# Starting the split weights and the stationary operands at multiples of 1,024 bytes of a partition

## What was changed

Four small buffers (ident, stat, b_rt, g_mix) are declared ahead of raw, three others (root_g, cw, ctl) ahead of hidT. Pads of 176, 96 and 168 floats stand ahead of hT, of the early and late mixer buffers, and of hidT; an unused buffer of 2,048 bytes goes. By the declared sizes raw, w_hi, w_lo, w_more, hT, cT, bT, hidT and xg then all begin at multiples of 1,024. The instructions are the same.

```diff
+PAD, PAD_MIX, PAD_E = 176, 96, 168
...
+        ident = sb("ident", [P, P])
+        stat = sb("stat", [P, 6, 4, T])
+        b_rt = sb("b_rt", [P, NR])
+        g_mix = sb("g_mix", [P, KD])
         raw = sb("raw", [P, RAW, HALF])
         w_hi = sb("w_hi", [P, SPLIT, HALF], F32R)
         w_lo = sb("w_lo", [P, SPLIT, HALF], F32R)
         xs = sb("xs", [P, T, D])
-        ident = sb("ident", [P, P])
...
-        g_mix = sb("g_mix", [P, KD])
...
-        b_rt = sb("b_rt", [P, NR])
-        stat = sb("stat", [P, 6, 4, T])
         neg_half = sb("neg_half", [P, T])
+        sb("to_a_kilobyte", [P, PAD])
         mix = ExitStack()
         hT_hi = sb("hT_hi", [P, KD, SEQ], F32R, mix)
...
         rinv = sb("rinv", [P, T * HEADS], F32, mix)
+        sb("mix_to_a_kilobyte", [P, PAD_MIX], F32, mix)
         early = ExitStack()
...
         comb = sb("comb", [P, NG + 1, EPG + 1])
-        sb("unused", [P, 512])
+        root_g = sb("root_g", [P, 1])
+        cw = sb("cw", [P, T, EPG + 1])
+        ctl = sb("ctl", [P, 2], I32)
+        sb("experts_to_a_kilobyte", [P, PAD_E])
         hidT_hi = sb("hidT_hi", [P, 2, 2, P], F32R)
         hidT_lo = sb("hidT_lo", [P, 2, 2, P], F32R)
         xf = sb("xf", [P, T, KD, P])
-        root_g = sb("root_g", [P, 1])
         y_hi = sb("y_hi", [P, D], F32R)
         y_lo = sb("y_lo", [P, D], F32R)
-        cw = sb("cw", [P, T, EPG + 1])
-        ctl = sb("ctl", [P, 2], I32)
```

## The computation

```python
h = rmsnorm(x, norm_mix)
(c_q, c_kv, k_r, sg_u, sg_v, cb, cc, ch, ga, gb, gc) = split_cols(h @ w_in, IN_SIZES)
y_a = mla_branch(c_q, c_kv, k_r, ...) @ w_a_out
y_b = spatial_gating_branch(sg_u, sg_v, ...) @ w_b_out
y_c = short_conv_branch(cb, cc, ch, conv_w) @ w_c_out
merged = sigmoid(ga) * y_a + sigmoid(gb) * y_b + sigmoid(gc) * y_c
x = x + merged @ w_o
h = rmsnorm(x, norm_ffn)
# hier_moe: group top-1, expert top-2, then for each expert e
gu = t @ w_gate_up[e]                               # 1024 -> 512
y = (silu(gu[:, :256]) * gu[:, 256:]) @ w_down[e]   # 256 -> 1024
out = out + combine[:, e:e + 1] * y
# and a last rmsnorm of x + out
```

## Baseline

| | |
|---|---|
| Time, median of 3 runs | 572.43 us (572.4 to 572.62) |
| Time of the profiled execution | 574.26 us, span 572.5 us |
| TensorE matmul (PE) busy | 545.9 us, 95% of the span |
| TensorE weight load (PEld) busy | 461.3 us, 81% |
| VectorE (DVE) busy | 421.3 us, 74% |
| ScalarE (ACT) busy | 340.1 us, 59% |
| Chain that ended last | PE 91%, of which line 1182 82% |
| Read from HBM | 142.01 MB, 250 GB/s over the span |

### Profiler output for the unedited kernel

How to read it: one execution, slowest core, us unless ns; L and a number is a source line. 1 busy time by engine, 2 the same in 40 slices (tenths; PEclk the granted TensorE clock), 3 DMA queues, 4 the chain that set the end, 5 groups by cost and what they waited for, 6 DMA issues and landing times.

```text
span 572.5 us, 6769 instructions
## 1 busy us (share of the span) xinstructions
PE 545.9 (95%) x2735; PEld 461.3 (81%) x2735; DVE 421.3 (74%) x435; ACT 340.1 (59%) x337; POOL 32.7 (6%) x62
## 2 busy tenths in 40 slices
PE   2999999999999999988999999999999999999992
PEld 2999898888888888877888888888888888888881
DVE  3684577766546565678788978898788887788855
ACT  6543736844543434325777767777577776677743
POOL 5332000000000000120000000000000000000002
PEclk9999999999999999977999999999999999999997
DMA  8987644644354554572899987999979999799201
GB/s 294 344 306 226 212 161 144 209 158 121 128 162 179 178 190 160 175 291 88 305 369 374 360 318 276 379 354 370 332 294 333 371 376 323 290 337 378 90 0 76
DMA packets 34946, 143.53 MB, mean 251 GB/s; under 512 B 2824, under 2 KB 4928, under 8 KB 22496
## 3 DMA queue, kind: packets, MB, share of 16 engines
q1 hardware_dynamic: 33840, 141.30, 69.0%
q0 software_dynamic: 784, 1.76, 1.0%
q10 hardware_dynamic: 288, 0.00, 0.0%
HBM read 142.01 MB, written 1.05 MB: 250 GB/s over the span
## 4 chain that ended last, share of the span: by engine, by line
PE 91%; DVE 3%; ACT 2%; DMA 1%; POOL 1%; issue 0%; SPq 0%; POOLq 0%; DVEq 0%; ACTq 0%
PE ps L1182 82%; PE ps L1451 3%; DMA raw<-in_w_in 1%; PE ps L1505 1%; PE ps L1495 1%; PE ps L1242 1%; PE ps L1264 1%; ACT w_hi L550 1%; PE ps L1355 1%; POOL x2g L535 1%; DVE w_lo L772 0%; PE ps L1464 0%; PE ps L1254 0%; POOL xf L522 0%; PE ps L1415 0%
## 5 line engine op out<-in xcount | busy, mean ns | idle before, releaser
L772 DVE TENSOR_TENSOR w_lo<-raw,w_hi 128x2048 fp32r<-128x2048 f32 (+2 forms) x99 | 222.4, 2248 | 77.9 <-ACT w_hi L550 77.8
L550 ACT ACTIVATE w_hi<-raw 128x2048 fp32r<-128x2048 f32 (+2 forms) x99 | 185.5, 1874 | 88.7 <-PE ps L1182 87.5
L1182 PE MATMUL ps<-w_hi,xg_hi 128*128 128x512 f32 x208 | 85.1, 409 | 0.0
L1182 PE MATMUL ps<-w_lo,xg_hi 128*128 128x512 f32 x208 | 82.9, 398 | 0.0
L1182 PE MATMUL ps<-w_hi,xg_lo 128*128 128x512 f32 x208 | 82.8, 398 | 0.0
L1182 PE MATMUL ps<-w_hi,hT_hi 128*128 128x512 f32 (+2 forms) x192 | 75.1, 391 | 0.5 <-DVE hT_lo L807 0.5
L1182 PE MATMUL ps<-w_hi,hT_lo 128*128 128x512 f32 (+2 forms) x192 | 73.7, 384 | 0.0
L1182 PE MATMUL ps<-w_lo,hT_hi 128*128 128x512 f32 (+2 forms) x192 | 73.4, 382 | 0.0
L1182 PEld LDWEIGHTS ps<-w_hi,xg_lo 128*128 128x128 f32 x208 | 39.5, 190 | 9.6
L1182 PEld LDWEIGHTS ps<-w_hi,xg_hi 128*128 128x128 f32 x208 | 39.8, 191 | 8.4
L1182 PEld LDWEIGHTS ps<-w_lo,xg_hi 128*128 128x128 f32 x208 | 39.6, 190 | 8.4
(11 more groups left out here) (262 smaller groups left out, 900.2 us busy)
## 6 DMA issues: line engine op xcount, KB each, us to landing
raw<-in_w_gate_up SPq DMA_DIRECT2D x52, 1024.0 KB, 4.9
raw<-in_w_in SPq DMA_DIRECT2D x22, 1024.0 KB, 5.3
raw<-in_w_down SPq DMA_DIRECT2D x20, 1024.0 KB, 5.1
raw_more<-in_w_gate_up SPq DMA_DIRECT2D x12, 1024.0 KB, 4.9
raw_more<-in_w_down SPq DMA_DIRECT2D x12, 1024.0 KB, 5.1
raw<-in_w_o SPq DMA_DIRECT2D x4, 1024.0 KB, 5.1
raw<-in_w_c_out SPq DMA_DIRECT2D x2, 1024.0 KB, 4.9
raw<-in_w_b_out SPq DMA_DIRECT2D x2, 1024.0 KB, 5.0
```

The lines of the kernel that those rows point to most:

```text
L550: act.activation(dst, src, ACT.Copy).then_inc(hi_ready, 1)
L772: dve.tensor_tensor(dst, src, hi, ALU.subtract).then_inc(lo_ready, 1)
L1182: ins = pe.matmul(dst, a, b, start=first and i == 0, stop=last and i == 2, skip_group_check=True)
```

## Expected

TensorE, busy without a gap, was taken to bound the kernel. Experts 1.4 to 3.7 us less, bT 0.6 less, hT perhaps 0.6 more: 1.4 to 4 us less, likely about 3, giving 569.5 us, range 563 to 573.5.

## Timing with the edit

Run time went down by 1.0%.

The kernel takes 567.08 us (median of 8 runs, 565.21 to 570.50) against 573.25 us before on the same chips (8 runs, 572.26 to 574.33). The ratio is 0.9896, with a 95% interval of 0.9879 to 0.9914: 4.9 to 6.9 us less.

The account below looks back on a forecast made before the run.

Parts of the forecast that it names:

- TensorE sets the time, and the DMA queues have room: Expert stage: TensorE is busy without a gap; the DMA queues, next fullest, have a few per cent left.
- Unequal starts are what made some pairs slow: Gate stage, same moving tiles: bT takes 233.0 ns, hT 228.9, differing in where they begin, 960 and 320 bytes past.
- A common start brings the slow pairs to between 228.9 and 230.8 ns: Experts: the mean expert goes from 8.355 us to 8.24 to 8.31, 0.045 to 0.115 us off each.
- the term for the 32 experts: Expert stage: 0.045 to 0.115 us off each expert, 1.4 to 3.7 us less over 32.
- hT's pairs are the fastest already and may lose 1 ns: Matmuls with hT stationary: may lose 1 ns each, 0.6 us over some 580.
- bT's gain 4.1 ns at most: The 144 matmuls with bT stationary: up to 4.1 ns less each, 0.6 us.
- strongest way to a slower kernel: Reads and split writes collide more at one residue: every pair at 233.3 ns, about 576 us; slower by over 0.2%: 0.16.
- half of the 15 to 20 ns: Matmuls of 512 columns: a larger open gain, half the excess above 213.3 ns removed, time near 560 us.

## Looking back

### Why the direction was right and the forecast gain half of the measured one

The forecast was 1.4 to 4 us less, most likely about 3; measured were 6.2 us (573.25 to 567.08 us). The main cause of these is that TensorE's matmuls of 512 columns start closer together when the moving operand (a slice of the weights) and the stationary one (the activations) begin at the same place modulo 256 bytes. All pairs together took 231.5 ns from start to start before and 227.65 after. That it is the distance between the two starts, and not the multiple of 1,024, was shown by moving the pads: with every buffer 160 bytes later the kernel took 568.56 us at the same 227.65 ns, and with the stationary operands alone 320 bytes off it took 574.59 us at 233.3 ns, as slow as the kernel before (574.0 us beside it). That 256 bytes is enough was shown with the stationary operands alone 768 bytes off: 567.11 us at 227.65 ns. Collisions with other engines or the DMA are not the cause, as the pace differed as much where VectorE, ScalarE and GpSimd all stood still (227.2 ns on 40 distances after, 233.2 ns on 49 with the stationary operands 320 bytes off), or no DMA packet was in flight (227.4 and 233.3 ns).

**TensorE sets the time, and the DMA queues have room.** Right. Through 130 us of the experts TensorE has no gap before or after, while the share of the DMA queues that is busy went from 0.94 to 0.95; a shorter matmul is a shorter kernel.

**Unequal starts are what made some pairs slow.** Right. The prediction read it off two stationary operands of the mixers with the same moving tiles, bT at 233.0 and hT at 228.9 ns. The kernel with the stationary operands 320 bytes off put the pairs at bT's pace (233.3 ns in the mean), and the one with the weights 320 bytes off put them at hT's (229.4 ns): the distances that bT and hT had had.

**A common start brings the slow pairs to between 228.9 and 230.8 ns.** This is the step that failed, by its size: it was 227.65 ns. Neither figure was the pace of a matched pair. The lower was that of hT, which began 192 bytes past the weights. The upper was the mean of an expert of 36 matmuls, 8.31 us, of which only twelve, those of xg (the gathered tokens) with w_more (the fourth slot of split weights), began at one residue; the other 24 ran at 232 to 233 ns. The pace of the matched twelve stood in the trace of the kernel before. Its timeline has them in another expert:

```profile
350.72 0.39 PE L1182 MATMUL ps<-w_more,xg_lo 128*128 128x512 f32 x1
350.95 0.62 PE L1182 MATMUL ps<-w_more,xg_hi 128*128 128x512 f32 x2
351.40 0.39 PE L1182 MATMUL ps<-w_more,xg_lo 128*128 128x512 f32 x1
351.63 0.62 PE L1182 MATMUL ps<-w_more,xg_hi 128*128 128x512 f32 x2
352.08 0.39 PE L1182 MATMUL ps<-w_more,xg_lo 128*128 128x512 f32 x1
352.31 0.62 PE L1182 MATMUL ps<-w_more,xg_hi 128*128 128x512 f32 x2
352.76 0.39 PE L1182 MATMUL ps<-w_more,xg_lo 128*128 128x512 f32 x1
```

Nine distances take 2.04 us, 226.7 ns each. At that pace an expert's 36 matmuls take 8.16 us; measured were 8.20. So the term for the 32 experts, forecast at 1.4 to 3.7 us, was (8.355 - 8.20) x 32 = 5.0 us, where 8.355 us is the mean of the 8.40 and 8.31 us that experts took before.

**hT's pairs are the fastest already and may lose 1 ns.** Wrong in sign: 229.1 to 227.4 ns, 0.8 us gained on the 451 counted. They were the least slow of the unmatched pairs. **bT's gain 4.1 ns at most.** Too small: 233.3 to 227.4, 5.9 ns.

**Left out:** the 288 products in which the weights are stationary and 256 columns of hT stream. They went the other way, from 116.4 to 119.9 ns, 1.0 us lost. A forecast with the matched pace and without this term would have come to 6.3 us on the 1,640 matmuls counted; with it, 5.3.

**The ways to the other side and further down.** The prediction's strongest way to a slower kernel, reads and writes that collide more when all share a residue, with about 576 us, did not come: no pair of 512 columns became slower by more than 1 ns in the mean (xg with w_more, at one residue before and after), and hT's got faster. The products of 256 columns lost 3.5 ns, and the runs don't show by what. Nor did half of the 15 to 20 ns go that the prediction saw above 213.3 ns for 512 columns at 2.4 GHz (half of the 426.7 ns measured at the lower clock level), which would have given 560 us: matched, 13 to 15 ns stay.

What happens inside TensorE is open. With only the low parts of hT and xg 64 bytes off, one run, the loss falls mostly on the matmul whose own stationary operand is off (7 ns), less on the one ahead (2 ns); this doesn't show what waits for what. The Trainium skill, page SBUF — State Buffer, section Who interferes with whom, says that TensorE has one read port for the moving operand and an independent one for weight loads, and that it never waits on anyone. A pace of 227 to 236 ns by the distance between the two starts is not what two wholly independent reads would lead one to expect, and the measurement decides. That no other engine holds TensorE up here agrees: the pace is the same where the others stand still. The Trainium skill, page SBUF — State Buffer, section Operand start alignment, asks only for a multiple of the element size, and says that this concerns legality and not speed; the kernels here, which all keep to it, show how far speed still depends on the start.

### What to carry to other kernels

When TensorE runs without a gap, compare the distance between the starts of matmuls of one shape, pair of operands by pair; a few ns that go with the names of the tiles and not with the stage may be a matter of where the buffers begin. Place buffers that stream 512 columns, matmul after matmul, at the same residue modulo 256 bytes as their stationary operand (0, 160 and 672 past a kilobyte did alike here). Look separately at the products with the roles exchanged, and at those where 512 and 256 columns alternate, which gained nothing. To forecast, take the pace of the matched pair from its own rows, never from a stretch in which it is mixed with others.

### What the runs showed of the hardware that was not expected

- At 512 columns the pace depends on the distance between the operands' starts modulo 256 bytes: 227 to 228.6 ns at 0 (whether both lie at 0, 160 or 672), 229 to 230 ns with the stationary operand 192 bytes on, 233 at 32 and at 64 (235 to 236 where only the low parts stood at 64), 234 at 96, 232 at 128. This holds where such matmuls follow one another: where three of 512 columns alternate with three of 256, with cT stationary, those of 512 took 231 ns each before at 64 and 232 after at 0.
- With 256 columns and the weights stationary, a shared start is not the best: 119.9 ns, against 115.0 with the weights 320 bytes off. The distance alone doesn't settle it, as the kernel before had the same distance modulo 256 and 116.4 ns.
- No penalty is seen at the lower clock, on the few matmuls that ran there. Where the experts begin, in a window from 265 to 270 us with a granted clock of 0.53 before, matmuls of 512 columns start 426 to 427 ns apart, with xg and the weights unmatched (seven before) as with them matched (one after): one column a cycle at 1.2 GHz would be 426.7 ns, with nothing on top.
- In the opening of the profile before, matmuls of 384 columns started 320 ns apart, one column a cycle at 1.2 GHz, and weight loads took 0.33 us as they did at a granted clock of 0.53, while the granted clock of that window reads 1.00. So the row seems not to show every slow stretch.
